# Moving the last layer's modulation beside the key and value products, and cutting the rest finer

## What was changed

- The third later layer's 48 chunks (numbers 96 to 143) are taken out of the schedule of the feed-forward unit. VectorE takes them eight at a time after the query results, beside the key and value products. They have six chunk buffers of their own and four sums of their own; the first six transfers are issued before the attention's bias table.
- TensorE adds up that layer's three groups of sums after the key product's seventh tile and after the value product's tiles 7 and 13, turns them after the value product, and VectorE writes the columns just before the attention's first maxima.
- The operations given to each unit of the feed-forward unit fall from 24 to 16 (first products) and from 22, 32, 32 to 14, 28, 28 (last product), and in the last product they are taken in ten pieces instead of four.
- `sum_up` of a unit is placed before the unit's products instead of after its second partial product.

```diff
@@ -68,9 +68,13 @@
 LATER = [(0, 1), (1, 0), (1, 1)]
 PAIRS_OF_LAYER = 6
 UNITS_13, UNITS_2 = FT // 2, KT // 2
-OPS_AT = [16] + [24] * UNITS_13 + [22, 32, 32]
+OPS_AT = [16] + [16] * UNITS_13 + [14, 28, 28]
 N_CHUNKS = 8 * PAIRS_OF_LAYER * len(LATER)
 CHUNKS, SUMS = 4, 4
+
+N_EARLY = 8 * PAIRS_OF_LAYER * 2
+LATE_CHUNKS, PER_SLOT = 6, 8
+LATE_SECTION = 2 + UNITS_13 + UNITS_2
 
 
 def conditions(pair):
@@ -98,7 +102,7 @@
 def schedule():
 
     out, section, taken = [], 0, 0
-    for i in range(N_CHUNKS):
+    for i in range(N_EARLY):
         cost = 2 * len(conditions(i // 8))
         items = [ITEMS_LATER.index((i // 8, s)) - SUMS for s in conditions(i // 8)] if i % 8 == 0 else []
         after = max([out[ends_quad(quad_of_item(x))] for x in items if x >= 0], default=-1)
@@ -106,7 +110,8 @@
             section, taken = section + 1, 0
         out.append(section)
         taken += cost
-    return out
+    assert out[-1] <= UNITS_13 + UNITS_2
+    return out + [LATE_SECTION + (i - N_EARLY) // PER_SLOT for i in range(N_EARLY, N_CHUNKS)]
 
 
 CHUNK_AT = schedule()
...
+        late_sums = [cut(spare, 1024 * i, 2, 512) for i in range(SUMS)]
+
+        def chunk_of(i):
+
+            if i < N_EARLY:
+                return chunk[i % CHUNKS].rearrange("p (h n) -> p h n", h=2)
+            return late_chunk[i % LATE_CHUNKS]
+
+        def sum_of_item(item):
+            if item < ITEMS_LATER.index((2 * PAIRS_OF_LAYER, 1)):
+                return sums[item % SUMS].rearrange("p (h n) -> p h n", h=2)
+            return late_sums[item % SUMS]
...
@@ -646,11 +669,15 @@
 
                 pair, k = divmod(i, 8)
                 b, layer = LATER[pair // PAIRS_OF_LAYER]
-                if i >= CHUNKS:
+                if CHUNKS <= i < N_EARLY:
                     sy.wait_ge(vec_done, at(VE, ("chunk", i - CHUNKS)))
+                if i >= N_EARLY + LATE_CHUNKS:
+                    sy.wait_ge(vec_done, at(VE, ("chunk", i - LATE_CHUNKS)))
                 src = w[("w_ada", "ada_w_2")[b]][layer].rearrange("(k p) n -> p k n", p=P)
                 n0 = 1024 * (pair % PAIRS_OF_LAYER)
-                sy.dma_start(chunk[i % CHUNKS], src[:, k, n0:n0 + 1024]).then_inc(chunk_full[i % CHUNKS], 16)
+                full_ = chunk_full[i % CHUNKS] if i < N_EARLY else late_full[i % LATE_CHUNKS]
+                sy.dma_start(chunk_of(i), src[:, k, n0:n0 + 1024].rearrange("p (h n) -> p h n", h=2)
+                             ).then_inc(full_, 16)
 
             def section_of(s):
...
-                return UNITS_13 + (s - first["ffn2"]) // 2 if first["ffn2"] <= s < first["qkv"] else -1
+                if s < first["ffn2"]:
+                    return -1
+                if s < first["qkv"]:
+                    return UNITS_13 + (s - first["ffn2"]) // 2
+                return LATE_SECTION - 1 + s - first["qkv"] - 4
+
+            def freed_by(i):
+
+                return CHUNK_AT[i - (CHUNKS if i < N_EARLY else LATE_CHUNKS)]
 
             chunks_in = 0
...
@@ -699,7 +734,10 @@
                         chunk_in(chunks_in)
                     chunks_in += 1
 
-                while 0 < chunks_in < N_CHUNKS and CHUNK_AT[chunks_in - CHUNKS] - 1 <= section_of(s - RING):
+                while 0 < chunks_in < N_EARLY and freed_by(chunks_in) - 1 <= section_of(s - RING):
+                    chunk_in(chunks_in)
+                    chunks_in += 1
+                while s > first["qkv"] + RING and chunks_in < N_CHUNKS and freed_by(chunks_in) - 1 <= section_of(s - RING):
                     chunk_in(chunks_in)
                     chunks_in += 1
                 if s == first["qkv"] + RING:
@@ -707,8 +745,13 @@
 
                     sy.wait_ge(pe_done, at(PE, ("norm sum", 2)))
                     sy.dma_start(late_consts, w["consts"][:, CO["dft_c"]:CO["turn"]]).then_inc(late_in, 16)
+                    assert chunks_in == N_EARLY
+                    for chunks_in in range(N_EARLY, N_EARLY + LATE_CHUNKS):
+                        chunk_in(chunks_in)
+                    chunks_in += 1
                     sy.dma_start(rb.rearrange("p h n -> p (h n)"), w["bias"]).then_inc(bias_in, 16)
                 if s == first["moe"]:
+                    assert chunks_in == N_CHUNKS
...
@@ -1368,11 +1411,10 @@
                 m.then_inc(pe_done, did(PE, ("part", q, s), *([("slot", s)] if q == 3 else [])))
 
             for u in range(UNITS_13):
+                sum_up(u)
                 for q in (1, 2, 5, 6, 7, 4, 3):
                     for i in range(2):
                         part13(u, i, q)
-                    if q == 2:
-                        sum_up(u)
                     if q == 7:
                         turn_later(u)
 
@@ -1465,9 +1507,9 @@
                 query(j)
             for n in range(4, 6):
                 pe.wait_ge(vec_done, at(VE, ("q1 raw", n)))
-            pe.wait_ge(vec_done, at(VE, ("later", 2)))
             product("k1", first["qkv"] + 4, 4, aT, slice(0, T), [1, 2],
-                    lambda j: pe.wait_ge(act_done, at(AC, ("k1", j))), of=2)
+                    lambda j: pe.wait_ge(act_done, at(AC, ("k1", j))), of=2,
+                    then=lambda j: sum_up(LATE_SUMS_AT[0]) if j == 6 else None)
             n = 0
             for half in range(4):
                 s = first["qkv"] + 8 + half
@@ -1479,7 +1521,12 @@
                         i = mm(bank[3 + n % 2][:, 0:256], aT[:, k, c * P:c * P + P], ws[:, k, :],
                                start=(k == 0), stop=(k == KT - 1))
                     i.then_inc(pe_done, did(PE, ("v1", n), *([("slot", s)] if c == 3 else [])))
+                    if n == 7:
+                        sum_up(LATE_SUMS_AT[1])
+                    if n == 13:
+                        sum_up(LATE_SUMS_AT[2])
                     n += 1
+            turn_later(LATE_SUMS_AT[2])
             pe.wait_ge(act_done, at(AC, ("v1", 15)))
             pe.wait_ge(act_done, at(AC, ("k1", 7)))
             def scores(u):
...
@@ -3195,15 +3247,17 @@
                     for i in range(2):
                         other_sums(2, i)
                 else:
-                    mods_part(g, 0, 4)
+                    mods_part(g, 0, 10)
                     ffn_part(4, n - 1)
+                    mods_part(g, 1, 10)
+                    mods_part(g, 2, 10)
                 ffn_part(2, n)
                 sums_2(n, (4,))
                 if n == 0:
                     for i in range(2):
                         other_sums(3, i)
                 else:
-                    mods_part(g, 1, 4)
+                    mods_part(g, 3, 10)
                 ffn_part(5, n)
                 if n == 0:
                     ve.wait_ge(vec_done, at(VE, ("g 2", 1)))
@@ -3211,22 +3265,30 @@
                         other_sums(4, i)
                     mods_part(g, 0, 2)
                 else:
-                    mods_part(g, 2, 4)
+                    mods_part(g, 4, 10)
+                    mods_part(g, 5, 10)
                 ffn_part(6, n)
                 columns_out(UNITS_13 + n - 1)
                 if n == UNITS_2 - 1:
-                    ve.wait_ge(pe_done, at(PE, ("summed", len(LATER_QUADS) - 1)))
+                    ve.wait_ge(pe_done, at(PE, ("summed", LAST_QUAD[1])))
                     _, layer2, piece2 = MODULATED[2]
                     shift2 = mods[:, 48 * layer2 + 8 * piece2:48 * layer2 + 8 * piece2 + KT, 1]
                     V.tensor_copy(raw_q[:, 0, TL:TL + 1], shift2[:, KT - 1:KT]
                                   ).then_inc(vec_done, did(VE, "query shift 7"))
                     V.tensor_copy(raw_q[:, 1:KT, TL], shift2[:, 0:KT - 1]
                                   ).then_inc(vec_done, did(VE, "query shift"))
-                mods_part(g, *((1, 2) if n == 0 else (3, 4)))
+                if n == 0:
+                    mods_part(g, 1, 2)
+                else:
+                    mods_part(g, 6, 10)
+                    mods_part(g, 7, 10)
                 ffn_part(3, n)
                 if n + 1 < UNITS_2:
                     sums_2(n + 1, (1, 3))
                 ffn_part(7, n)
+                if n:
+                    mods_part(g, 8, 10)
+                    mods_part(g, 9, 10)
             ve.wait_ge(vec_done, at(VE, ("ffn part", 7, UNITS_2 - 1)))
             V.tensor_scalar(raw_query(KT - 1)[:, 0:TL], hT[:, KT - 1, LAT], gs[:, GS[2], KT - 1, 1:2], None, ALU.mult
                             ).then_inc(vec_done, did(VE, "raw query"))
@@ -3244,10 +3306,15 @@
             scaled(2, slice(0, T), lambda: [query(j) for j in range(2)])
             for j in range(2, KT):
                 query(j)
+            products_by_partition(chunks_at(LATE_SECTION))
             ve.wait_ge(bias_in, 16)
             flat = rb.rearrange("p h (r k) -> p (h r) k", k=GRID_W)
             op("rb 0", V.tensor_tensor(flat, flat, wide(const("win", 64)[:, None, :], 96, 64), ALU.mult))
+            products_by_partition(chunks_at(LATE_SECTION + 1))
```

(31 more changed lines are left out.)

## The computation

```
m_lat = jnp.split((silu(c) @ w_ada[i] + b_ada[i])[:, None, :], 6, axis=-1)   # w_ada[i]: 1024 x 6144
m_ctx = jnp.split(silu(c_ctx) @ w_ada[i] + b_ada[i], 6, axis=-1)
...
a = modulate(rms_norm(h, norm_mix[i]), m[0], m[1])
h = h + m[2] * mixer_or_attention(a)
h = h + m[5] * channel_mixer(modulate(rms_norm(h, norm_ffn[i]), m[3], m[4]))
```

## The kernel as it stood

| what | before |
|---|---|
| median of 3 runs | 2937.36 us (2933.72 to 2937.67) |
| the profiled execution's own time | 2940.91 us |
| span of the profile | 2939.1 us |
| TensorE matmul busy | 2819.7 us (96%) |
| VectorE busy | 1313.9 us, line 2598 alone 210.5 us in 308 operations |
| mean granted TensorE clock | 0.985 of full |
| modulation chunks, second block (96) and first block (48) | 512.0 KB each, landing in 5.0 and 5.1 us |

### Its profile

How to read it: one execution, slowest core, us unless ns; L and a number is a source line. 1 busy time by engine, 2 the same in 40 slices (tenths; PEclk the granted TensorE clock), 3 DMA queues, 4 the chain that set the end, 5 groups by cost and what they waited for, 6 DMA issues and landing times.

```text
span 2939.1 us, 52035 instructions
## 1 busy us (share of the span) xinstructions
PE 2819.7 (96%) x22046; PEld 2030.3 (69%) x22046; DVE 1313.9 (45%) x2701; ACT 555.7 (19%) x1310; POOL 84.4 (3%) x91
## 2 busy tenths in 40 slices
PE   7999899999899988999899999999999999999998
PEld 4454699995678777756654555445558778878887
DVE  2567777775889787304420111101112355122621
ACT  2213333231211100214400000000002223011300
POOL 0000100001000000100100000000000010001000
PEclk9999899999999999999999999999999999999999
DMA  7232001003697887420399999999974335532452
GB/s 269 99 145 84 1 1 44 1 16 110 174 292 214 254 261 270 154 86 15 131 343 393 376 371 370 384 394 378 370 280 134 124 101 153 148 115 86 144 158 58
DMA packets 319386, 551.05 MB, mean 187 GB/s; under 512 B 14816, under 2 KB 241504, under 8 KB 315968
## 3 DMA queue, kind: packets, MB, share of 16 engines
q1 hardware_dynamic: 319168, 547.83, 53.3%
HBM read 546.73 MB, written 1.05 MB: 186 GB/s over the span
## 4 chain that ended last, share of the span: by engine, by line
PE 84%; DVE 7%; DMA 4%; ACT 2%; issue 2%; SPq 0%; DVEq 0%; ACTq 0%
PE bank L1643 15%; PE bank L833 8%; PE bank L1659 8%; PE bank L1842 8%; PE bank L1903 8%; PE bank L1116 6%; PE bank L1366 4%; PE bank L912 3%; DVE mix L2598 2%; DMA arena<-in_ada_w 2%; PE bank L1427 2%; PE bank L1479 2%; PE bank L1277 2%; PE bank L1100 1%; DMA arena<-in_w_ada 1%
## 5 line engine op out<-in xcount | busy, mean ns | idle before, releaser
L1643 PE MATMUL bank<-ring,arena 128*32 128x352 f32 x5376 | 402.1, 459 | 1.7 <-DVE small L3346 1.7
L1643 PEld LDWEIGHTS bank<-ring,arena 128*32 128x32 f32 x5376 | 179.4, 110 | 219.2 <-issue 195.0
L2005 ACT ACTIVATE arena<-bank 128x256 f32<-128x256 f32 (+3 forms) x351 | 131.9, 383 | 613.3 <-PE bank L1307 132.5
L1842 PE MATMUL bank<-a,ring 128*128 128x260 f32 x1024 | 226.4, 383 | 0.0
L1903 PE MATMUL bank<-arena,ring 128*128 128x256 f32 x1024 | 221.3, 379 | 0.0
L2598 DVE SCALAR_TENSOR_TENSOR mix<-arena,csil,mix 128x512 f32<-128x512 f32 x308 | 210.5, 750 | 21.7 <-DMA arena<-in_ada_w 16.4
L3413 DVE TENSOR_TENSOR arena<-arena,bank 128x352 f32<-128x352 f32 x48 | 25.0, 521 | 433.0 <-ACT arena L2309 433.0
L1842 PEld LDWEIGHTS bank<-a,ring 128*128 128x128 f32 x1024 | 194.1, 190 | 30.3 <-issue 0.8
L1659 PE MATMUL bank<-ring,arena 128*32 128x256 f32 x3840 | 213.3, 379 | 0.0
L1903 PEld LDWEIGHTS bank<-arena,ring 128*128 128x128 f32 x1024 | 194.6, 190 | 26.5
L833 PE MATMUL bank<-a,ring 128*128 128x256 f32 (+1 forms) x640 | 194.2, 464 | 0.0
(11 more groups left out here) (550 smaller groups left out, 3793.5 us busy)
## 6 DMA issues: line engine op xcount, KB each, us to landing
ring<-in_moe_w SPq DMA_DIRECT2D x224, 704.0 KB, 9.1
ring<-in_moe_w SPq DMA_DIRECT2D x160, 512.0 KB, 6.4
ring<-in_mlp_w SPq DMA_DIRECT2D x64, 1024.0 KB, 5.4
arena<-in_ada_w SPq DMA_DIRECT2D x96, 512.0 KB, 5.0
arena<-in_w_ada SPq DMA_DIRECT2D x48, 512.0 KB, 5.1
ring<-in_ffn_w SPq DMA_DIRECT2D x44, 512.0 KB, 7.2
arena<-in_moe_w SPq DMA_DIRECT2D x32, 704.0 KB, 10.0
h<-in_w_ada SPq DMA_DIRECT2D x8, 2048.0 KB, 7.9
```

Of the source, the lines that this page charges most:

```text
L1643: i = mm(b[32 * t:32 * t + 32, 0:PART], ac_[:, g, 32 * k:32 * k + 32], by_tile(ws[i_], t), start=(k == 0), stop=(k == KT - 1), skip_group_ ...
L1842: m = mm(bank[RAW_BANKS[j % len(RAW_BANKS)]][:, 0:TL + 4], ws[:, k, j % 2 * P:j % 2 * P + P], raw[:, k, :], start=(k == 0), stop=(k == KT ...
L2005: act(dst, src, ACT.Copy, scale=scale).then_inc(act_done, did(AC, name))
```

## Measured

The kernel now needs 1.5% less time.

The kernel after took 2891.45 us (median of 4 runs, 2890.22 to 2892.15), the kernel before beside it 2936.24 us: a ratio of 0.9848, 95% interval 0.9831 to 0.9865, so 44.8 us or 1.5% less.

What follows compares the result with a forecast made beforehand. TensorE sets the time, held up in the feed-forward unit by VectorE and chunk transfers. Of 35 us lost there 23 us return, about 2 us are paid for columns and a late sum: 2937 - 21 = 2916 us, range 2902 to 2931 us.

Steps and rivals of the forecast that it cites:

- the time lost in the feed-forward unit, 35 us: Feed-forward unit: TensorE loses 27 us in three stretches and perhaps 8 us, an estimate, in like stretches beside them.
- two thirds recovered: Feed-forward unit: 23 us of the 35 us lost come back; the start of the last product keeps its chain of sums.
- The one-hot sums ahead of the products: Feed-forward unit: placing these sums earlier should shorten VectorE's 21.6 us of waiting for line 1307.
- The work beside the key and value products: Key and value products: 111 us with 13.45 us of VectorE work, so 82 us of moved work fit.
- the columns and a late sum: Before the attention's first maxima: writing the moved layer's columns and a late sum cost about 2 us, an estimate.
- The way to a slower kernel, by transfers: Key and value products: 33.7 MB take 118 us at 286 GB/s, TensorE waits 15 us; 2944 us possible; slower has chance 0.05.

## Afterwards

### Why the prediction missed the size of the gain

**The cause was named rightly in its main part.** The prediction said that VectorE and the chunk transfers hold TensorE up in the feed-forward unit, and that taking 96 VectorE operations, 68.5 us, out of it lets the steady units run at TensorE's pace. With the move alone, the order as before, the kernel took 2891.56 us, as much as with the whole change (2891.45 us). With 72.4 us of VectorE work that changes no value added to the stage of the changed kernel, and no transfer, it took 2915.92 us. With 48 transfers added and no VectorE work it took 2892.08 us. So the main cause of the 44.8 us is VectorE's load beside TensorE in the feed-forward unit: put back alone, it cost 21.6 us. The stage with the new order but without the move is 28.7 us longer than that of the changed kernel, moved sums left out; the 7 us between the two are open, late chunks among the possible causes. The load need not exceed TensorE's at the mean for this. VectorE was busy 23.0 us a unit of the first products before and 19.3 us after, at the mean, beside 24.2 us of TensorE's products.

**The term that failed: the time lost in the feed-forward unit, 35 us.** The prediction measured 27 us in three stretches (980 to 1040, 1072 to 1095, 1150 to 1180) and put "perhaps 8 us more" on like stretches beside them, so that even with all of it recovered the time came out no lower than 2902 us, the lower bound of the range. The stage shrank by 52.1 us (464.6 to 412.5 us); less the 3.5 us of sums that moved, 48.6 us of lost time came back. Waits of 0.6 to 4.1 us were spread over nearly the whole stage, and those from 2.06 us up brought some 1.8 us of slow issue with them, at a lower granted clock: idle time alone fell by 31 us, and busy time for the same products by another 17.6 us. The loss of the whole stage could be read off before: it has 924 products of two instructions each, 1848, and at the pace of an undisturbed run of the same trace (176 instructions from 921.38 to 959.37 us, 0.216 us each) they take 399 us; 464.6 us less that and some 12 us of one-hot sums and turning leaves 54 us. The three stretches hold about 25 of these: the prediction's pace of 0.209 us was taken over 60 us with 16 instructions of one-hot sums among the 287, which took 0.12 us each, and so came out too short. The rest of the stage lost some 29 us, and not 8.

**The second term that failed: two thirds recovered.** Of the 54 us 48.6 came back, nine tenths, and TensorE's waits for VectorE fell from 32.5 to 1.5 us. The prediction kept a third back, naming the start of the last product, where VectorE has a chain of sums of its own. The waits of 3.3 and 3.6 us there vanished too. With the new order alone, and this unit's share of chunk operations still at 22, waits of 4.4 and 2.8 us stood there; with the move alone, and the share at 14, none above 1.2 us did. The sum of the measured parts then closes: 52.1 us in the stage less 3.6 us behind it are 48.5 us, against 48.7 us between the two profiled spans (the medians differ by 44.8 us; the profiled execution of before took 2940.91 us, 4.7 more than its median).

**The one-hot sums ahead of the products.** The prediction credited them with shortening 21.6 us of VectorE's waiting. They do (5.9 us with the order alone), and alone, with ten pieces for four, they are worth 18 us: 2921.61 against 2939.84 us. In the changed kernel they are worth nothing, since VectorE's waits no longer reach TensorE: with the move alone VectorE waited 7.4 us for a one-hot sum and TensorE 1.7 us for VectorE. A gain of the order and a gain of the load were two ways to the same idle time, and must not be added.

**The work beside the key and value products.** The prediction had 82 us of VectorE fit into 111 us. It took 77 us, the last addition ended at 1276.7 us, and the one-hot sum that needs it stood at 1295.8 us, so 19 us were in hand. The cost of 2 us for the columns and a late sum was about nothing: the stretch grew by 3.6 us, and 3.5 of these are three one-hot sums of 1.0 us and a turning, which the prediction rightly booked as moved and not added. VectorE's columns cost the attention's first maxima nothing that shows, as they come 1.2 us behind the first product in both kernels.

**The way to a slower kernel, by transfers,** took 286 GB/s as what the engines can give. Beside the key product they gave 360 GB/s at a share of 1.02, so the 33.7 MB were no trouble. The Trainium skill, "DMA: Bandwidth & Descriptors", Specifications, puts the memory limit of a core at about 358 GB/s. The stretch came to it, but a slice of the changed kernel's profile behind it, in the mixture of experts, reached 398 GB/s, so for this kernel on one core it is no ceiling. That transfers can hold this stage up was shown with 96 more of them: 303 GB/s in the first products, 39.9 us of waiting for chunks in VectorE's additions and 2909.52 us.

### What to carry to other kernels

Where a helper engine works beside the one that sets the time, count its load where it falls, unit by unit, and leave it room. In this kernel 19.3 us of VectorE work at the mean beside 24.2 us of TensorE's products cost nothing, and 22.8 to 23.0 us cost idle time and a slower clock after it, though the sum was still below TensorE's; where between them the cost begins was not measured. Room in another unit doesn't help (with 24 instead of 16 operations a unit and the same total the kernel took 2904.30 us). Size what such a move can give from the whole stage, its length less the bound engine's instructions at its undisturbed pace, and not from the worst stretches. Here reordering and unloading won back the same idle time, so do the unloading first and see what the order still gives.

### What the runs showed of the hardware

What a short wait of TensorE costs beyond itself is not settled by its length. In the kernel before, every wait from 2.06 to 4.12 us in the feed-forward unit was followed by a lower granted clock (0.50 to 0.71 over the next 3 us) and some 1.8 us of slower issue, and none from 0.56 to 1.75 us was. But with up to 24 operations a unit and the last layer moved, a wait of 3.49 us was followed by 16 instructions in 3.69 us, full pace, and one of 2.94 us in the same kernel by 16 in 5.22 us; with the added VectorE work, 24 instructions took 5.42 us behind a wait of 2.47 us, full pace again. What decides between them stays open.

Beside TensorE's key product the 16 DMA engines moved 360 GB/s for 55.8 us without a slower product: its 128 instructions took 55.10 us at 96 GB/s before and at 360 GB/s after.
